# Two more weight pieces split ahead at stage borders, a shorter post-norm chain, later room for splits, and maxima in front of the former join

### What is the reference?

```python
for i in range(DEPTH_2):
    a = _rmsnorm(h, g_mix_pre[i])
    m = _chunked_gmlp(a, ...) if i % N_MIXERS == 0 else _diff_attention(a, ...)
    h = h + _rmsnorm(m, g_mix_post[i])
    f = _sqrelu_mlp(_rmsnorm(h, g_ffn_pre[i]), f_w_up[i], f_w_down[i])
    h = h + _rmsnorm(f, g_ffn_post[i])
    gate = jax.nn.sigmoid(_rmsnorm(h, g_ple_pre[i]) @ ple_w_gate[i] + ple_b_gate[i])
    e = gate * (p[i] @ ple_w_proj[i])
    h = h + _rmsnorm(e, g_ple_post[i])
```

### Which lines change?

The release of a room counts one piece later, unless the piece is wanted at once. At the last half of tile 1 `get_ahead` lets a third piece be split on VectorE and a fourth with its rest on GpSimd. In the post-norm the mean of the first half is taken when that half is done, the reciprocal root comes in front of the multiplication with the gain where the source is a bank, and the multiplication comes in front of the squares where it is not. `find_scale` is deferred to 7 units in a line of its own. In the attention the scores of head i come in front of the join of head i-1.

```diff
-                         freed=(splits[n - RAW_SLOTS].on("dve"),) if n >= RAW_SLOTS else ()))
+                         freed=(splits[n - RAW_SLOTS].mark,) if n >= RAW_SLOTS else ()))
...
-            if between_stages[0] and len(splits) >= begun[0] + 2:
+            if between_stages[0] and len(splits) >= begun[0] + ahead[0]:
                 break
             split_next()
 
+    ahead = [2]
+
+    def get_ahead():
+
+        if between_stages[0] and ahead[0] == 2:
+            ahead[0] = 3
+            advance()
+            if len(splits) < min(len(released) + SPLIT_SLOTS, len(stream)):
+                split_next("pool")
+
     def stage_ends():
         between_stages[0] = True
+        ahead[0] = 2
...
     def release(item):
-        released.append((item.on("pe"),))
+        if last_use:
+            released.append(last_use.pop())
+        last_use.append((item.on("pe"),))
         advance()
+
+    def split_wanted(n):
+
+        if len(splits) <= n and last_use:
+            released.append(last_use.pop())
+            advance()
...
+        elif late:
+            defer(lambda: scaled_rows(0), 2)
+            defer(lambda: scaled_rows(1), 2)
         else:
             scaled_rows(0)
             scaled_rows(1)
         defer(lambda: turn_half(0), 4 + late)
         defer(lambda: turn_half(1), (6 if t == 1 else 5) + late)
-        defer(find_scale, (6 if t == 1 else 5) + late)
+        defer(find_scale, 7 + t * late, scales_later)
...
     def post_norm_part(t, half, source, mark, bank, gain, then):
+        both = parts.setdefault(t, [])
+        if both and t == 1:
+            get_ahead()
+        tmp, freed = temps.take()
+
+        def gained(*ready):
+            v = add("gained", to=tmp[:, 0:COLS], source=source, gain=gain.ap(P, half * COLS, COLS),
+                    ready=(*ready, gain.mark()), freed=freed).on("dve")
...
         ss, a = square_sum(source, mark)
-        tmp, freed = temps.take()
-        v = add("gained", to=tmp[:, 0:COLS], source=source, gain=gain.ap(P, half * COLS, COLS),
-                ready=(a, gain.mark()), freed=freed).on("dve")
+        if bank is None:
+            v = gained(mark)
+        if not both:
+            m0 = stat()
+            add("first_mean", to=m0, source=ss, ready=(a,))
+        else:
+            r = stat()
+            p, _ = rsqrt_of_first(r, both[0][3], (ss, a))
         if bank is not None:
-            banks.give(bank, v)
+            v = gained(a)
...
+            if i < len(heads):
+                scored[i] = diff_scores(*heads[i])
             if 0 <= i - 1 < len(heads):
                 joined[i - 1] = join(*scored.pop(i - 1), heads[i - 1][0])
-            if i < len(heads):
-                scored[i] = diff_scores(*heads[i])
...
         def split(it):
+            if it.engine == "pool":
+                on.wait_ge(signal["split.act"], it.n + 1)
+                pool.tensor_tensor(it.lo, it.source, it.hi.bitcast(F32), ALU.subtract).then_inc(signal["split.pool"], 1)
```

More of the change, by code:

```diff
@@ L201 @@
     "load": (), "gain": (), "fetch": (), "store": (), "region": (),
-    "split": ("act", "dve"), "product": ("pe",), "turn": ("pe", "act", "dve"), "lift": ("pe", "act"),
-    "square": ("act",), "rsqrt": ("dve", "pool"), "rows": ("dve",), "gained": ("dve",),
+    "split": ("act", "dve", "pool"), "product": ("pe",), "turn": ("pe", "act", "dve"), "lift": ("pe", "act"),
+    "square": ("act",), "rsqrt": ("dve", "pool"), "first_mean": ("dve",), "rows": ("dve",), "gained": ("dve",),
     "add_normed": ("dve",), "add_half": ("dve",), "add_whole": ("dve",), "glu_gate": ("act",), "glu_up": ("dve",),
@@ L277, in two_blocks, with defer @@
     row_free = {t: () for t in ALL_TILES}
-    later, chores, ticks, done = deque(), deque(), [0], [0]
-    def defer(fn, units=3):
-        later.append([units, fn])
+    later, scales_later, chores, ticks, done = deque(), deque(), deque(), [0], [0]
+    def defer(fn, units=3, line=None):
+        (later if line is None else line).append([units, fn])
     def chore():
@@ L294, in tick @@
         done[0] -= COLS
[L295 to L298, removed]
+        for line in (later, scales_later):
+            for item in line:
+                item[0] -= 1
+            while line and line[0][0] <= 0:
+                line.popleft()[1]()
         ticks[0] += 1
@@ L304, in flush @@
     def flush():
-        while later:
-            later.popleft()[1]()
-    loads, splits, released = [], [], []
+        for line in (later, scales_later):
+            while line:
+                line.popleft()[1]()
+    loads, splits, released, last_use = [], [], [], []
     begun, between_stages = [0], [False]
@@ L314, in load_next, with split_next @@
         loads.append(add("load", slot=n % RAW_SLOTS, to=raw[:, n % RAW_SLOTS, :, 0:b.n], source=b.source(j),
-                         freed=(splits[n - RAW_SLOTS].on("dve"),) if n >= RAW_SLOTS else ()))
-    def split_next():
+                         freed=(splits[n - RAW_SLOTS].mark,) if n >= RAW_SLOTS else ()))
+    split_count = Counter()
+    def split_next(engine="dve"):
         n = len(splits)
@@ L320, in split_next @@
         slot = n % SPLIT_SLOTS
+        split_count[engine] += 1
         splits.append(add("split", source=raw[:, n % RAW_SLOTS, :, 0:b.n], hi=w_hi[:, slot, :, 0:b.n],
-                          lo=w_lo[:, slot, :, 0:b.n],
+                          lo=w_lo[:, slot, :, 0:b.n], engine=engine, mark=(f"split.{engine}", split_count[engine]),
                           freed=released[n - SPLIT_SLOTS] if n >= SPLIT_SLOTS else ()))
@@ L436, in go @@
             advance()
-            item = add("product", split=splits[b.at[j]].on("dve"), bank_freed=freed, first=j == 0, last=j == b.pieces - 1,
+            split_wanted(b.at[j])
+            item = add("product", split=splits[b.at[j]].mark, bank_freed=freed, first=j == 0, last=j == b.pieces - 1,
                        to=held[b, t][0:n, 0:b.n],
@@ L486, in products_by_feature @@
                     cols = slice(f * P, (f + 1) * P)
-                    item = add("product", split=splits[b.at[j]].on("dve"), bank_freed=freed if j == i == 0 else (),
+                    item = add("product", split=splits[b.at[j]].mark, bank_freed=freed if j == i == 0 else (),
                                first=j == i == 0, last=j == b.pieces - 1 and i == per - 1,
@@ L511, in rsqrt_of_halves, with rsqrt_of_first @@
         item = add("rsqrt", sums=sums, m0=m0, m=m, to=o, eps=eps, half=minus_half[0:n, 0:1])
+        return item.on("pool"), (m, item.on("dve"))
+    def rsqrt_of_first(o, m0, last):
+        m = stat()
+        item = add("rsqrt", sums=[last], n_means=order.count["first_mean"], m0=m0, m=m, to=o, half=minus_half[:, 0:1])
         return item.on("pool"), (m, item.on("dve"))
@@ L602, in post_norm_part @@
     def post_norm_part(t, half, source, mark, bank, gain, then):
-        ss, a = square_sum(source, mark)
-        tmp, freed = temps.take()
-        v = add("gained", to=tmp[:, 0:COLS], source=source, gain=gain.ap(P, half * COLS, COLS),
-                ready=(a, gain.mark()), freed=freed).on("dve")
+        both = parts.setdefault(t, [])
[5 more added lines that the diff above has]
+                    ready=(*ready, gain.mark()), freed=freed).on("dve")
+            if bank is not None:
+                banks.give(bank, v)
+            if both:
+                gain.done(v)
+            return v
+        ss, a = square_sum(source, mark)
+        if bank is None:
[6 more added lines that the diff above has]
+            p, _ = rsqrt_of_first(r, both[0][3], (ss, a))
         if bank is not None:
-            banks.give(bank, v)
-        parts.setdefault(t, []).append((half, tmp, v, (ss, a)))
-        if len(parts[t]) < 2:
+            v = gained(a)
+        if not both:
+            both.append((half, tmp, v, m0))
             return
[L613 to L617, removed]
+        both = sorted([parts.pop(t)[0][0:3], (half, tmp, v)], key=lambda x: x[0])
         def add_to_h(half):
-            _, tmp, v, _ = both[half]
+            _, tmp, v = both[half]
             done = add("add_normed", to=h[t][:, HALVES[half]], part=tmp[:, 0:COLS], scale=r, ready=(p, v)).on("dve")
@@ L2011, in split @@
         def split(it):
-            on.wait_ge(signal["split.act"], it.n + 1)
-            dve.tensor_tensor(it.lo, it.source, it.hi.bitcast(F32), ALU.subtract).then_inc(signal["split.dve"], 1)
+            if it.engine == "dve":
+                on.wait_ge(signal["split.act"], it.n + 1)
+                dve.tensor_tensor(it.lo, it.source, it.hi.bitcast(F32), ALU.subtract).then_inc(signal["split.dve"], 1)
         def turn(it):
@@ L2019, in rsqrt, with first_mean @@
         def rsqrt(it):
[L2020 to L2024, removed]
+            if len(it.sums) == 2:
+                ss0, ready0 = it.sums[0]
+                on.wait_all([ready0])
+                on.step(dve.tensor_scalar(it.m0, ss0, 1.0 / D, it.eps, ALU.mult, ALU.add))
+                on.settle()
```

(14 more changed lines are left out.)

### What does the profiler show before the change?

The page is one execution under the profiler, slowest core; times in us unless marked ns, Lnnn a source line. Parts: engine busy times, 40 slices in busy tenths (PEclk is TensorE's granted clock), DMA queues, the critical chain, the costliest instruction groups (busy, mean ns, idle before and its releaser), DMA issues.

```text
span 1316.1 us, 18714 instructions
## 1 busy us (share of the span) xinstructions
PE 1246.2 (95%) x7425; PEld 1069.1 (81%) x7425; DVE 786.2 (60%) x1242; ACT 655.0 (50%) x1025; POOL 85.6 (7%) x134
## 2 busy tenths in 40 slices
PE   7999999997999999999998999999799779999997
PEld 7999998585777799988786998887576467998875
DVE  5565554377666756544667665537676447665455
ACT  6454434454554645443655554435465436554434
POOL 3000001031000000000100000001003210000000
PEclk9999999898999999999999999999898789999999
DMA  8675555262334647655755555647453226556542
GB/s 233 180 235 164 186 180 150 82 195 80 97 121 154 205 138 231 194 181 162 237 179 172 188 184 179 214 151 206 144 193 109 83 64 208 177 172 206 185 141 81
DMA packets 112615, 218.52 MB, mean 166 GB/s; under 512 B 7314, under 2 KB 12450, under 8 KB 112400
## 3 DMA queue, kind: packets, MB, share of 16 engines
q1 hardware_dynamic: 111248, 214.62, 51.6%
q0 software_dynamic: 1280, 2.71, 1.4%
HBM read 216.22 MB, written 1.08 MB: 165 GB/s over the span
## 4 chain that ended last, share of the span: by engine, by line
PE 79%; DVE 9%; ACT 5%; issue 3%; DMA 2%; POOL 1%; DVEq 0%; POOLq 0%; SPq 0%; ACTq 0%
PE bank L1728 25%; PE bank L1730 25%; PE bank L1729 25%; DVE weights_lo L2013 3%; PE bank L1739 2%; ACT weights_hi L1844 2%; ACT prob L1985 1%; ACT prob L1918 1%; DMA weights_raw<-in_ple_w_proj 1%; ACT squares L1863 1%; PE bank L1818 1%; DVE h L2071 1%; DVE row L2031 1%; DVE prob L2341 1%; DMA h<-in_x 0%
## 5 line engine op out<-in xcount | busy, mean ns | idle before, releaser
L2013 DVE TENSOR_TENSOR weights_lo<-weights_raw,weights_hi 128x1024 fp32r<-128x1024 f32 (+1 forms) x396 | 468.4, 1198 | 327.2 <-ACT weights_hi L1844 326.2
L1844 ACT ACTIVATE weights_hi<-weights_raw 128x1024 fp32r<-128x1024 f32 (+1 forms) x396 | 402.3, 1033 | 320.6 <-PE bank L1730 284.8
L1728 PE MATMUL bank<-x_t_hi,weights_hi 128*128 128x256 f32 (+1 forms) x1088 | 309.8, 285 | 1.8 <-DVE weights_lo L2013 1.8
L1730 PE MATMUL bank<-x_t_hi,weights_lo 128*128 128x256 f32 (+1 forms) x1088 | 307.6, 283 | 0.0
L1729 PE MATMUL bank<-x_t_lo,weights_hi 128*128 128x256 f32 (+1 forms) x1088 | 307.2, 282 | 0.0
L1728 PE MATMUL bank<-weights_hi,x_t_hi 128*128 128x512 f32 (+3 forms) x584 | 242.6, 415 | 24.0 <-DVE weights_lo L2013 17.3
L1729 PE MATMUL bank<-weights_lo,x_t_hi 128*128 128x512 f32 (+3 forms) x584 | 232.5, 398 | 0.0
L1730 PE MATMUL bank<-weights_hi,x_t_lo 128*128 128x512 f32 (+3 forms) x584 | 231.0, 396 | 0.0
L1728 PEld LDWEIGHTS bank<-x_t_hi,weights_hi 128*128 128x128 f32 x1088 | 205.4, 189 | 2.7 <-DVE weights_lo L2013 2.2
L1729 PEld LDWEIGHTS bank<-x_t_lo,weights_hi 128*128 128x128 f32 x1088 | 205.8, 189 | 0.1
L1730 PEld LDWEIGHTS bank<-x_t_hi,weights_lo 128*128 128x128 f32 x1088 | 205.2, 189 | 0.0
(11 more groups left out here) (300 smaller groups left out, 1320.4 us busy)
## 6 DMA issues: line engine op xcount, KB each, us to landing
weights_raw<-in_ffn_w_in SPq DMA_DIRECT2D x80, 512.0 KB, 4.6
weights_raw<-in_f_w_up SPq DMA_DIRECT2D x64, 512.0 KB, 4.2
weights_raw<-in_f_w_down SPq DMA_DIRECT2D x64, 512.0 KB, 4.7
weights_raw<-in_ffn_w_out SPq DMA_DIRECT2D x44, 512.0 KB, 4.6
weights_raw<-in_w_in SPq DMA_DIRECT2D x32, 512.0 KB, 3.8
weights_raw<-in_b_w_qkv SPq DMA_DIRECT2D x24, 512.0 KB, 4.7
weights_raw<-in_a_w_in SPq DMA_DIRECT2D x16, 512.0 KB, 5.1
weights_raw<-in_ple_w_gate SPq DMA_DIRECT2D x16, 512.0 KB, 4.4
```

The source lines that it names most:

```text
L1728: pe.matmul(it.to, sh, mh, start=it.first and i == 0, stop=False)
L1730: last = pe.matmul(it.to, sl, mh, start=False, stop=it.last and end)
L1844: act.activation(it.hi, it.source, ACT.Copy).then_inc(signal["split.act"], 1)
L2013: dve.tensor_tensor(it.lo, it.source, it.hi.bitcast(F32), ALU.subtract).then_inc(signal["split.dve"], 1)
```

### How fast was the old version?

| | |
|---|---|
| median of 3 runs | 1312.46 us (1310.5 to 1314.2) |
| profiled execution, its own time | 1317.88 us |
| span of the profile | 1316.1 us |
| mean granted TensorE clock | 0.976 of full speed |
| busy: TensorE matmuls | 1246.2 us (95%) |
| busy: VectorE | 786.2 us (60%) |
| busy: ScalarE | 655.0 us (50%) |
| busy: GpSimd | 85.6 us (7%) |

### What happened to the run time?

About level: a run takes 0.47% more time than it did.

| | before | after |
|---|---|---|
| median of 5 runs | 1310.87 us (1309.77 to 1314.20) | 1319.08 us (1317.55 to 1320.25) |
| ratio, 95% interval | 1 | 1.0047 (1.0031 to 1.0064) |
| profiled execution / its span | 1317.88 / 1316.1 us | 1320.25 / 1318.3 us |
| mean granted TensorE clock | 0.976 | 0.978 |

The change made the kernel slower, by 0.47%. The interval leaves out 1, the sign is not the forecast one, and 1319.08 us lies outside the forecast's range of 1290 to 1312 us. The profiled execution of the kernel before was itself 7 us slower than that kernel's median, so the two traces are only 2.2 us apart.

A forecast was written before the change was run, and what follows sets the result against it. TensorE, busy 95% of the span, was taken to bound the kernel. Of 18.3 us of border waits 12.2 us go, with 0.7 us at the end 12.9 us: 1312.5 - 12.9 = 1299.6, so 1300 us, between 1290 and 1312.

The forecast's parts named there:

- Splits issued one piece later change only their place in the queues, so no cost and little gain.: Queues of ScalarE and VectorE: a piece's room is freed by the same product, so nothing entered the sum.
- Two thirds of 18.3 us of border waits go.: Stage borders from 690 us on: two more pieces split ahead feed TensorE during the chain, saving 12.2 us.
- The chain is 0.69 us shorter.: Post-norm chain: root no longer behind the gain multiplication; shortens borders, and gives 0.7 us at the kernel's end.
- Nothing for the attention's maxima in front of the join.: Attention: putting the maxima in front of the former join was given nothing in the sum.
- The strongest way to the other side: Six borders grow 1.14 us each: VectorE's split lengthens the chain, GpSimd's comes late; about 1319 us; chance of slower 0.06.

### Why was the prediction wrong?

**The main cause.** The kernel got slower because rooms for split weights count as free one piece later. In stages that use all six rooms ahead, that left 18 pieces whose split stands directly in front of the product that needs it. In the queues of ScalarE and VectorE, which run in order, such a split stands behind work that itself waits for TensorE, so TensorE stands still for that work and the split together. Five such waits, 2.89, 2.89, 2.17, 3.71 and 3.71 us, are 15.4 us, and a slower clock behind most of them adds to that (a matmul took 0.63 us behind the wait at 926 us and 0.40 us in front of it). With the later release alone taken out of the changed kernel the five waits were gone and the time was 1308.84 us instead of 1319.08 us, which is faster than the kernel before (1313.29 us in the same runs). Put into the kernel before alone, it made the same five matmuls wait and the time 1339.39 us instead of 1313.29 us. Kept in the changed kernel, but with the room handed out two pieces ahead of need, it left none of the five waits, and the time was 1292.95 us.

**"Splits issued one piece later change only their place in the queues, so no cost and little gain."** This is the step that failed: a term put at nothing. The first half is right: a room is freed by the same product as before. The conclusion is wrong, because in a queue that runs in order the place can be a wait. As written the rule cost about 10 us in the changed kernel and 26.1 us in the kernel before. The missing lead could have been read from the code: a release that comes with the next release never comes in time where the next release needs the piece first. The term was wrong in the other direction too: where some lead is left, the later release gives 15.9 us (1308.84 us with rooms at once, 1292.95 us with late rooms and two pieces of lead). Part of that is less waiting for turned rows, 14.3 us against 7.3 us; the rest is not explained.

**"Two thirds of 18.3 us of border waits go."** They did not go. With the pieces ahead, the shorter chain and the deferred scale, but rooms given back at once and the attention's join in front of the maxima, the kernel took 1314.71 us against 1313.29 us, and TensorE's waits around the borders were 19.6 us against 19.7 us: it now waits for turned rows where it had waited for weights. The prediction named that shift and gave it a third; in that kernel it took all. The pieces ahead, from which the prediction took its gain, cost time there. By the ratio to the kernel before in the same runs it was 1.0014 with both, 0.9955 (1308.95 us) without the piece on GpSimd, and 0.9928 (1305.56 us) with neither, so both together cost about 11 us. How is not shown. The split of 2.5 us on GpSimd does stand in front of the root that the chain wants, which started 1.66 us after its mean was ready; but without that piece TensorE waited longer at the borders, 24.9 us, and what fell was the time at the lower clock. What the pieces do beside late rooms with two pieces of lead was not tried.

**"The chain is 0.69 us shorter."** At the end of the kernel the mechanism was right, and the size too. VectorE's last operations are, in the kernel before and then in the changed one:

```profile
1309.12 0.69 DVE L2251 TENSOR_TENSOR row<-bank,temp 128x512 f32<-128x512 f32 x1 [0.77 <-ACT temp L1953]
1310.60 0.69 DVE L2067 TENSOR_TENSOR temp<-row,gains 128x512 f32<-128x512 f32 x1 [0.79 <-ACT squares L1863]
...
1312.26 1.41 DVE L2071 SCALAR_TENSOR_TENSOR h<-temp,stats,h 128x512 f32<-128x512 f32 x2 [0.66 <-POOL stats L2418]
```

```profile
1312.02 0.69 DVE L2313 TENSOR_TENSOR row<-bank,temp 128x512 f32<-128x512 f32 x1 [0.77 <-ACT temp L2007]
1312.74 0.69 DVE L2129 TENSOR_TENSOR temp<-row,gains 128x512 f32<-128x512 f32 x1
...
1314.44 1.42 DVE L2133 SCALAR_TENSOR_TENSOR h<-temp,stats,h 128x512 f32<-128x512 f32 x2 [0.66 <-POOL stats L2485]
```

From the gated rows to the end of the last addition it is 4.55 us before (1309.12 to 1313.67) and 3.84 us after (1312.02 to 1315.86), 0.71 us less. Here the multiplication with the gain no longer waits for the squares. Over all borders the shorter chain and the deferred scale, without any piece ahead, gave more than the prediction's 0.7 us: 1305.56 us against 1314.13 us. How much of these 8.6 us is the chain's stays open, since the two were not tried apart.

**"Nothing for the attention's maxima in front of the join."** They give about 6 us: 1308.84 us with them in front, 1314.71 us with the join in front.

**The strongest way to the other side** was that the additional split on VectorE lengthens the chain at six borders and the piece on GpSimd comes too late, about 1319 us. It had the right sign and, by luck, the right time, but not the reason, since the loss came from the rooms. That the pieces ahead can cost more than they give was right.

From one kernel to the next the four parts are: the pieces ahead with the chain and the scale +1.4 us (1314.71 against 1313.29), the maxima's order -5.9 us, late rooms with lead -15.9 us, the missing lead +26.1 us. They add up by construction, to 5.8 us; the first comparison measured 8.2 us between the medians and 6.2 us by its ratio. They hold for this order of steps: the later release as written, +10.2 us here, was +26.1 us in the kernel before.

### What carries over to other kernels?

A rule that delays handing out a buffer by one step is to be checked against every stage that uses all buffers ahead: count, for each transfer or split, how many products lie between its place in the queue and its first use, and look for zeros. Here 18 pieces had none, and five of them made TensorE wait. An engine that is 49% busy can still hold up the whole kernel for 3.7 us if ready work stands in its queue behind work that waits. Work moved ahead onto an idle engine can stand in front of a short operation that a critical chain wants from the same engine: here a split of 2.5 us on GpSimd held up a root of 0.54 us by 1.66 us, though that this delay is what the piece cost was not shown.

### What did the runs show of the hardware?

The price of a gap in TensorE's work is not the gap alone, and gaps of the same length don't cost the same. The kernel after in stretches: us, busy time (and instructions) of TensorE, weight loads, VectorE, ScalarE and GpSimd, then granted clock, DMA share and GB/s. The first three are around the wait in front of 442.52 us, the others around that in front of 636.15 us.

```profile
434.00:439.60 5.60, 5.60 (x28) 4.21 (x26) 3.79 (x7) 3.66 (x5) 1.46 (x1) 1.00 0.66 199
439.60:442.50 2.90, 0.03 (x1) 0.00 (x0) 1.95 (x3) 2.74 (x6) 0.00 (x0) 1.00 0.85 316
442.50:448.00 5.50, 5.48 (x24) 4.47 (x25) 1.47 (x3) 2.13 (x4) 0.56 (x1) 1.00 0.36 111
...
628.00:633.20 5.20, 5.20 (x26) 4.15 (x26) 3.41 (x4) 3.14 (x5) 0.46 (x1) 1.00 0.89 260
633.20:636.10 2.90, 0.07 (x1) 0.00 (x0) 1.92 (x3) 2.71 (x6) 0.00 (x0) 0.86 1.06 396
636.10:642.30 6.20, 6.14 (x15) 4.86 (x16) 0.28 (x2) 0.73 (x3) 0.56 (x1) 0.51 0.41 140
```

Both times TensorE had been busy throughout and then stood idle for 2.9 us. After the first the granted clock stayed at 1.00 (2.4 GHz); after the second it fell to about one half (1.2 GHz) for some 6 us, and only 15 matmuls ran in 6.2 us where 24 had run in 5.5 us. So two equal waits differ in their price, here by about 3 us, and a comparison of two kernels by waits alone can miss as much as the waits themselves: with the piece on GpSimd taken out TensorE waited longer at the borders (24.9 us against 19.6 us), and the kernel was faster (1308.95 us against 1314.71 us).

A split of the same 128x1024 elements took 2.51 to 3.17 us on GpSimd (median 2.73 us, five of them) and 1.20 us on average on VectorE.
